# Forgetting attention: weights turned two pairs behind the scores, eight score buffers over the residual rows, copies split three to one

## The diff under test

- TensorE's order becomes: the scores of pair p, the turning of pair p-2, the weighing of pair p-3.
- The SBUF rows of scores go from four to eight. They are placed over the tile of the residual rows, whose reading back from DRAM moves from this stage to the latent attention's, two stages later.
- A group may be turned once the group two before it has been copied. The last group of each pair is copied by VectorE, all others (three of four, or one of two for pairs with up to 512 keys) by ScalarE.
- VectorE's order for each step is: take both units of pair p, copy the last group of pair p-2, normalise both units of pair p-1. ScalarE's order is: take out the result of pair p-4, copy the groups of pair p-2, the exponentials of pair p.

```diff
--- before.py
+++ after.py
@@ -678,11 +678,13 @@
 
 def mla_loads(nc, k, st, l):
 
-    wo_in, gain_in = st.sem("wo_in"), st.sem("gain_in")
+    wo_in, gain_in, x_back = st.sem("wo_in"), st.sem("gain_in"), st.sem("x_back")
 
     def sp_part(sp):
+        sp.dma_start(k.x[:], k.d_xs[:, :, :]).then_inc(x_back, 16)
         sp.dma_start(k.wo[:], k.w_out[bass.ds(l, 1)].rearrange("a (c p) n -> p (a c) n", p=P)).then_inc(wo_in, 16)
         sp.dma_start(k.gain[:], bc(k.norm_ffn[bass.ds(l, 1), :], P, D)).then_inc(gain_in, 16)
+        sp.wait_ge(x_back, 16)
         sp.wait_ge(wo_in, 16)
         sp.wait_ge(gain_in, 16)
 
@@ -847,51 +849,39 @@
     with Stage(nc) as st:
         scores, maxed, exped, inv, normed = st.sem("scores"), st.sem("maxed"), st.sem("exped"), st.sem("inv"), st.sem("normed")
         p_turned, pt_act, pt_dve = st.sem("p_turned"), st.sem("pt_act"), st.sem("pt_dve")
-        out_ready, out_took, x_back = st.sem("out_ready"), st.sem("out_took"), st.sem("x_back")
-        probs = st.sb("probs_fox", [P, 4, S])
+        out_ready, out_took = st.sem("out_ready"), st.sem("out_took")
+        probs = over_again(nc, "probs_fox", [P, 8, S], F32, k.x_end)
         pT = st.sb("pT_fox", [P, 4, T, P])
         nmax = st.sb("nmax_fox", [P, 4])
         total = st.sb("total_fox", [P, 4])
-        groups = []
-        for u in range(2 * N):
-            i = pairs[u // 2][0]
-            for b0 in range(0, i + 1, 4):
-                groups.append((u, b0, min(4, i + 1 - b0)))
-        ahead_of = lambda u: sum(g[0] < u for g in groups)
-
-        def emptied(eng, n):
-
-            if (n + 1) // 2:
-                eng.wait_ge(pt_act, (n + 1) // 2)
-            if n // 2:
-                eng.wait_ge(pt_dve, n // 2)
-
-        def empty(eng, unit, u, par):
-
-            for g in range(ahead_of(u), ahead_of(u + 1)):
-                if g % 2 != par:
-                    continue
-                _, b0, m = groups[g]
-                eng.wait_ge(p_turned, g + 1)
-                if u >= 4:
-
-                    eng.wait_ge(out_ready, u // 2 - 1)
-                src = k.ps[:, 4 + g % 2, 0:m * P].rearrange("p (b s) -> p b s", b=m)
-                dst = pT[:, u % 4, b0:b0 + m, :]
-                if par == 0:
-                    unit.activation(dst, src, ACT.Copy).then_inc(pt_act, 1)
-                else:
-                    unit.tensor_copy(dst, src).then_inc(pt_dve, 1)
+        groups, of_pair = [], []
+        for p, (i, _) in enumerate(pairs):
+            of_pair.append(len(groups))
+            for u in (2 * p, 2 * p + 1):
+                groups += [(u, b0, min(4, i + 1 - b0)) for b0 in range(0, i + 1, 4)]
+        of_pair.append(len(groups))
+        last_of_pair = {g - 1 for g in of_pair[1:]}
+
+        def emptied(eng, g):
+
+            by_dve = sum(n in last_of_pair for n in range(g + 1))
+            if g in last_of_pair:
+                eng.wait_ge(pt_dve, by_dve)
+            else:
+                eng.wait_ge(pt_act, g + 1 - by_dve)
+
+        def source(g):
+            m = groups[g][2]
+            return k.ps[:, 4 + g % 2, 0:m * P].rearrange("p (b s) -> p b s", b=m)
+
+        def target(g):
+            u, b0, m = groups[g]
+            return pT[:, u % 4, b0:b0 + m, :]
 
         def keys(u):
             return (pairs[u // 2][0] + 1) * P
 
         with nc.Block() as block:
-            @block.sync
-            def _(sp):
-                sp.dma_start(k.x[:], k.d_xs[:, :, :]).then_inc(x_back, 16)
-                sp.wait_ge(x_back, 16)
-
             @block.tensor
             def _(pe):
                 def score(p):
@@ -908,20 +898,22 @@
                         nc.tensor.matmul(k.ps[:, 2 * j + i // 4, (m - 1) * P:m * P], k.ident_b[:], k.mask_fox[:], start=False,
                                          stop=True, skip_group_check=True).then_inc(scores, 1)
 
-                def turn(u):
-                    pe.wait_ge(normed, u + 1)
-                    for g in range(ahead_of(u), ahead_of(u + 1)):
-                        _, b0, m = groups[g]
+                def turn(p):
+                    for g in range(of_pair[p], of_pair[p + 1]):
+                        u, b0, m = groups[g]
+                        if b0 == 0:
+                            pe.wait_ge(normed, u + 1)
                         if g >= 2:
-                            emptied(pe, g - 1)
+                            emptied(pe, g - 2)
                         for b in range(m):
                             last = nc.tensor.transpose(k.ps[:, 4 + g % 2, b * P:(b + 1) * P],
-                                                       probs[:, u % 4, (b0 + b) * P:(b0 + b + 1) * P], k.c("ident"))
+                                                       probs[:, u % 8, (b0 + b) * P:(b0 + b + 1) * P], k.c("ident"))
                         last.then_inc(p_turned, 1)
 
                 def weigh(p):
                     i, h = pairs[p]
-                    emptied(pe, ahead_of(2 * p + 2))
+                    emptied(pe, of_pair[p + 1] - 2)
+                    emptied(pe, of_pair[p + 1] - 1)
                     if p >= 2:
 
                         pe.wait_ge(out_took, p - 1)
@@ -931,41 +923,53 @@
                                                     pT[:, (2 * p + j) % 4, b, :], start=(b == 0), stop=(b == i))
                     last.then_inc(out_ready, 1)
 
-                score(0)
-                for p in range(N + 1):
-                    if p + 1 < N:
-                        score(p + 1)
+                for p in range(N + 3):
                     if p < N:
-                        turn(2 * p)
-                        turn(2 * p + 1)
-                    if p >= 1:
-                        weigh(p - 1)
+                        score(p)
+                    if 0 <= p - 2 < N:
+                        turn(p - 2)
+                    if 0 <= p - 3:
+                        weigh(p - 3)
 
             @block.scalar
             def _(act):
-                for u in range(2 * N + 4):
-                    if 2 <= u < 2 * N + 2:
-                        empty(act, nc.scalar, u - 2, 0)
-                    if u < 2 * N:
-                        act.wait_ge(maxed, u + 1)
-                        row = probs[:, u % 4, 0:keys(u)]
-                        nc.scalar.activation(row, row, ACT.Exp, bias=nmax[:, u % 4:u % 4 + 1], scale=-1.0,
-                                             accum_out=total[:, u % 4:u % 4 + 1]).then_inc(exped, 1)
-                    if u >= 4 and u % 2 == 0:
-                        p = u // 2 - 2
-                        i, h = pairs[p]
-                        act.wait_ge(out_ready, p + 1)
-                        nc.scalar.activation(k.yT[:, h // 2, i * P:(i + 1) * P], k.ps[:, 6 + p % 2, 0:P], ACT.Copy).then_inc(out_took, 1)
+                def exp(u):
+                    act.wait_ge(maxed, u + 1)
+                    row = probs[:, u % 8, 0:keys(u)]
+                    nc.scalar.activation(row, row, ACT.Exp, bias=nmax[:, u % 4:u % 4 + 1], scale=-1.0,
+                                         accum_out=total[:, u % 4:u % 4 + 1]).then_inc(exped, 1)
+
+                def empty(p):
+                    if p >= 2:
+
+                        act.wait_ge(out_ready, p - 1)
+                    for g in range(of_pair[p], of_pair[p + 1] - 1):
+                        act.wait_ge(p_turned, g + 1)
+                        nc.scalar.activation(target(g), source(g), ACT.Copy).then_inc(pt_act, 1)
+
+                def take_out(p):
+                    i, h = pairs[p]
+                    act.wait_ge(out_ready, p + 1)
+                    nc.scalar.activation(k.yT[:, h // 2, i * P:(i + 1) * P], k.ps[:, 6 + p % 2, 0:P], ACT.Copy).then_inc(out_took, 1)
+
+                for p in range(N + 4):
+                    if 0 <= p - 4:
+                        take_out(p - 4)
+                    if 0 <= p - 2 < N:
+                        empty(p - 2)
+                    if p < N:
+                        exp(2 * p)
+                        exp(2 * p + 1)
 
             @block.vector
             def _(dve):
                 def take(u):
                     i, h = pairs[u // 2]
                     dve.wait_ge(scores, u + 1)
-                    if u >= 4:
-                        dve.wait_ge(p_turned, ahead_of(u - 3))
+                    if u >= 8:
+                        dve.wait_ge(p_turned, of_pair[u // 2 - 3])
                     src = k.ps[:, 2 * (u % 2):2 * (u % 2) + 2, :].rearrange("p b n -> p (b n)")[:, 0:keys(u)]
-                    nc.vector.tensor_tensor_reduce(probs[:, u % 4, 0:keys(u)], src, k.less[:, h + u % 2, 0:keys(u)], -1.0, 3.0e38,
+                    nc.vector.tensor_tensor_reduce(probs[:, u % 8, 0:keys(u)], src, k.less[:, h + u % 2, 0:keys(u)], -1.0, 3.0e38,
                                                    ALU.add, ALU.min, nmax[:, u % 4:u % 4 + 1]).then_inc(maxed, 1)
 
                 def normalise(u):
@@ -974,16 +978,26 @@
                     t = total[:, u % 4:u % 4 + 1]
```

(26 more changed lines are left out.)

## The computation

```python
def reference(x, ...):
    for l in range(DEPTH):                       # 2 layers
        proj = rms_norm(x, norm_mix[l]) @ w_in[l]
        p_a, p_b, p_c, p_d = jnp.split(proj, MIX_SPLITS, axis=-1)
        y = jnp.concatenate([short_conv_mixer(p_a, ...), forgetting_attention(p_b, ...),
                             ssd_mixer(p_c, ...), latent_attention(p_d, ...)], axis=-1)
        x = x + y @ w_out[l]
        x = x + hierarchical_moe(rms_norm(x, norm_ffn[l]), ...)
    return rms_norm(x, norm_final)

def forgetting_attention(p, forget_bias):
    q, k, v, f_logit = jnp.split(p, [GROUP_WIDTH, 2 * GROUP_WIDTH, 3 * GROUP_WIDTH], axis=-1)
    cum = jnp.cumsum(jax.nn.log_sigmoid(f_logit + forget_bias), axis=1).transpose(0, 2, 1)
    # for each block of 128 queries and each head:
    #   s = q k^T / 8 + (cum[query] - cum[key]), masked to key <= query
    #   out = softmax(s) @ v
```

## Where the time went without the edit

| | |
|---|---|
| median of 3 runs | 2169.48 us (2166.2 to 2170.97) |
| profiled execution | 2171.07 us, span 2169.2 us |
| mean granted clock of TensorE, share of full speed | 0.919 |
| busy share of the span: PE, PEld, DVE, ACT, POOL | 85%, 68%, 56%, 44%, 32% |
| forgetting attention, first layer | lines L905 to L968, from about 291 us |
| forgetting attention, second layer | the same lines, until about 1440 us |

### Profiler output for the unedited kernel

One profiled execution on the slowest core, in us unless ns is written; L12 is line 12 of the kernel. 1 busy time (PEld: TensorE's weight loads), 2 busy tenths in 40 slices (PEclk: granted clock), 3 DMA queues, 4 the chain that ended last, 5 costly groups with the idle time before them and its releaser, 6 DMA issues. The chain is left out here.

```text
span 2169.2 us, 27613 instructions
## 1 busy us (share of the span) xinstructions
PE 1834.5 (85%) x10160; PEld 1466.3 (68%) x10168; DVE 1217.6 (56%) x1816; ACT 951.5 (44%) x1439; POOL 697.3 (32%) x384
## 2 busy tenths in 40 slices
PE   5999987789993999998179999877889949999970
PEld 4888965656783777776068899465568837777750
DVE  4431246756436788886453202567573268888845
ACT  4212334345322777775142122443452237777741
POOL 2000000400001799997020000022000029999952
PEclk9999989889995999999689999899899959999985
DMA  6111120020005899995451111100200069999935
GB/s 237 40 58 40 40 117 1 1 88 1 30 39 199 296 365 376 370 366 206 167 161 39 59 40 60 78 1 1 88 2 39 39 233 356 372 364 362 360 124 242
DMA packets 123086, 328.49 MB, mean 151 GB/s; under 512 B 31032, under 2 KB 54840, under 8 KB 119360
## 3 DMA queue, kind: packets, MB, share of 16 engines
q1 hardware_dynamic: 104224, 293.04, 36.7%
q0 software_dynamic: 18720, 33.60, 4.2%
HBM read 306.61 MB, written 54.56 MB: 166 GB/s over the span
## 5 line engine op out<-in xcount | busy, mean ns | idle before, releaser
L2054 DVE TENSOR_TENSOR w_low<-w_raw,w_high 128x2048 fp32r<-128x2048 f32 x130 | 374.9, 2915 | 117.4 <-ACT w_high L1980 117.1
L1980 ACT ACTIVATE w_high<-w_raw 128x2048 fp32r<-128x2048 f32 x192 | 363.0, 1914 | 49.3 <-DMA w_raw<-in_expert_w_up_dram 37.8
L1810 POOL TENSOR_TENSOR w_low<-w_raw,w_high 128x2048 fp32r<-128x2048 f32 x62 | 285.9, 4611 | 45.3 <-ACT w_high L1980 43.9
L1908 PE MATMUL banks<-w_high,xT_hi 128*128 128x512 f32 x512 | 215.5, 421 | 21.1 <-issue 14.6
L1178 POOL MEMSET Cg<- 128x512 f32 x2 | 1.1, 526 | 663.3 <-POOLq L163 663.3
L196 POOL TENSOR_SCALAR ssq<-ssq 128x1 f32<-128x1 f32 x56 | 18.0, 322 | 599.2 <-ACT over L1509 453.8
L1909 PE MATMUL banks<-w_high,xT_lo 128*128 128x512 f32 x512 | 205.3, 401 | 0.0
L1910 PE MATMUL banks<-w_low,xT_hi 128*128 128x512 f32 x512 | 205.1, 401 | 0.0
L439 PE MATMUL banks<-h_hi,w_hi 128*128 128x512 f32 x448 | 179.4, 400 | 7.7 <-DVE h_lo L562 7.7
L440 PE MATMUL banks<-h_lo,w_hi 128*128 128x512 f32 x448 | 177.7, 397 | 0.0
L441 PE MATMUL banks<-h_hi,w_lo 128*128 128x512 f32 x448 | 177.6, 396 | 0.0
(11 more groups left out here) (328 smaller groups left out, 4039.2 us busy)
## 6 DMA issues: line engine op xcount, KB each, us to landing
w_raw<-in_expert_w_gate_dram SPq DMA_DIRECT2D x128, 512.0 KB, 5.4
w_raw<-in_expert_w_up_dram SPq DMA_DIRECT2D x128, 512.0 KB, 13.6
w_raw<-in_expert_w_down_dram SPq DMA_DIRECT2D x64, 1024.0 KB, 15.9
w_ring<-in_w_in_dram SPq DMA_DIRECT2D x18, 1024.0 KB, 5.3
yg<-y_rows SPq DMA_DIRECT2D x16, 1024.0 KB, 7.2
x_saved<-x_res SPq DMA_DIRECT2D x8, 1024.0 KB, 11.1
x_res<-x_saved SPq DMA_DIRECT2D x2, 4096.0 KB, 12.8
wo<-in_w_out_dram SPq DMA_DIRECT2D x2, 4096.0 KB, 13.3
```

Source lines behind the costliest of these rows:

```text
L1810: nc.gpsimd.tensor_tensor(low[:, n % RAW, :], raw[:, n % RAW, :], high[n % HIGH][:], ALU.subtract).then_inc(low_pool, 1)
L1908: nc.tensor.matmul(out, hi, w_hi[:, :, c, :], start=(part == 0 and c == 0), stop=False)
L1980: nc.scalar.activation(high[n % HIGH][:], raw[:, n % RAW, :], ACT.Copy).then_inc(high_set, 1)
L2054: nc.vector.tensor_tensor(low[:, n % RAW, :], raw[:, n % RAW, :], high[n % HIGH][:], ALU.subtract).then_inc(low_dve, 1)
```

## On the chip

The edit saved 1.6% of the run time.

| | before | after |
|---|---|---|
| median of 4 runs each | 2170.22 us | 2134.06 us |
| ratio of the times, 95% interval | | 0.9837 (0.9817 to 0.9858) |
| profiled execution | 2171.07 us, span 2169.2 us | 2134.18 us, span 2132.4 us |
| busy PE, PEld, DVE, ACT, POOL | 85%, 68%, 56%, 44%, 32% | 85%, 69%, 57%, 45%, 33% |
| forgetting attention, layer 1 and 2 | 83.7 and 85.6 us | 68.0 and 68.1 us |

The kernel became 1.6% faster, 36 us, where 16 us had been forecast. The two stages in which the forgetting attention runs are 15.6 and 17.5 us shorter, 33.1 us in all. TensorE's share of busy time over the whole span is 85% in both kernels, so that number shows nothing of it.

The account below looks back on a forecast made before the run. In the forgetting attention a ring of waits between TensorE and VectorE was the bound, no engine being full; 16 x (0.93 - 0.35) = 9 us a layer, 18 us for both, less 2 us for the clock, gave 2153 us, range 2145 to 2163.

Parts of the forecast that it names:

- the ring: Forgetting attention: TensorE and VectorE wait for each other; TensorE waits 0.93 us per pair for the normalised row, which goes.
- the clock: Forgetting attention: TensorE, running denser, gets a lower clock, for which 2 us are taken off the gain.
- TensorE as the new limit: Forgetting attention after the change: TensorE bounds each step, about 4.5 us of work at 768 keys; VectorE and ScalarE stay below.
- The waits given back: Turning through two banks: the third group waits for ScalarE's copies, put at 0.35 us on each of 16 pairs.
- The size of the removed idle time: First layer's forgetting attention: TensorE's wait ahead of the turning, 14.9 us for 16 pairs, 0.93 us each, goes.
- The moved read at no cost: Residual rows' read moves to a stage much longer than the transfer, at no cost.

## Looking back

### Why the prediction was wrong: the ring was read rightly, the clock with the wrong sign and the gain too small

The main cause of the measured outcome is that TensorE no longer waits for a row that is normalised after its own latest scores. The two attention stages fell from 83.7 and 85.6 us to 68.0 and 68.1 us, 33.1 us of the 36.8 us between the two spans. The 14.9 and 14.3 us that TensorE waited for normalised rows in the two layers are gone. With only the buffers and the moved read the kernel took 2165.8 us beside 2165.1 us for the kernel before; with the whole change but the old split of the copies 2132.4 us; with the whole change and the transfer put back into the stage 2132.2 us; with the turning only one pair behind 2241.5 us, with 32.1 us of that wait in each stage. So the new order of the engines with its two-pair lag carries the gain; read and split add nothing that these runs can show, and the eight buffers are what the lag was laid out on. What the lag would give under VectorE's old order, or with four buffers, no run shows.

The prediction said 2153 us, a gain of 16 us: per layer 14.9 us of waits removed and 5.6 us of new waits given back, and 2 us lost in all to a lower clock.

- **The ring, and TensorE as the new limit: right.** After the change TensorE is busy 61.1 of 68.0 us and goes from scores to turning to weighing to scores with one gap in a step.
- **The waits given back: right in place, and in sum partly by luck.** Forecast were 5.6 us a layer, as 0.35 us on each of 16 pairs, ahead of a pair's third group, which waits for ScalarE's copy of the first. Measured were 4.8 us there, but as 0.4 to 0.7 us on each of the last eight pairs alone. The prediction itself had said that pairs up to 512 keys hardly wait, and had put 0.3 to 0.5 us on the others, which would have been 2.4 to 4 us. Another 1.7 us stand ahead of scores in the earliest pairs, where 0.5 us stood before.
- **The clock: wrong in sign, and the largest single error.** The forecast took 2 us off because TensorE would run denser; no run shows such a loss. In the kernel before, TensorE ran at 1.2 GHz for 13.7 and 20.5 us in the two layers, and in the changed one for 6.8 us in each. In pairs of layers with the same order, each microsecond at 1.2 GHz cost 0.29 to 0.33 us. By these prices 20.5 us less of it over both layers is about 6.4 us gained, an estimate, 8.4 us from the forecast's 2 us lost. The forecast had treated density as a load that pulls the clock down; the granted share of 1.00 late in the old stage gave no reason for that, and the changed kernel is at 1.00 there too, with TensorE busy 91% instead of 78% of the time. Why the stretch became shorter stays open. It begins in the earliest pairs in both kernels, and TensorE was busy for 88% of it in the first layer of either. One and the same order had stretches of different length in its two layers: 13.7 and 20.5 us in the old one, 10.2 and 20.5 us with only buffers and read moved, 6.8 us and none in the new one with the transfer put back. The Trainium skill, "TensorE: Matmul & The Clock Gate", Part 1, section "What's actually happening", has it that "activity releases the throttle". The trace agrees in so far as the clock came back each time while TensorE was at work, but no run varied the density alone.
- **The size of the removed idle time: too small.** The forecast's 14.9 us was the idle total of one row of the turning, which covers 130 of the layer's 144 turned blocks and holds 13.9 us for normalised rows and 0.9 us for another reason; over the whole stage the wait for normalised rows alone happens to be 14.9 us too. TensorE's whole idle time, stage length less busy time, was 17.7 and 17.1 us, and 6.9 us are left in each layer: 21.0 us removed in all where 18 was forecast. In the old tail alone, two further waits of 0.9 us, on other lines or for another reason, went with the ring.
- **Busy time at the same clock: not in the sum.** What remains of the 33.1 us after 21.0 us of idle time and 6.4 us for the clock, 5.7 us, is less busy time for the same work. The turning of 1024 keys for two heads took 1.04 + 1.32 us before, in rows parted by a wait of 1.25 us, and 1.09 + 1.06 us after, parted by 0.66 us. Matmul ends are modelled in the trace and the clock's part is an estimate, so this term is what is left over, not a cost that was measured by itself.
- **The rest: not explained by the change.** The rest of the span, all other stages together, differs by 3.6 us. It differs by more between two of the other kernels, which change nothing there against the changed kernel (1994.4 us with only buffers and read moved, 2002.1 us with the changed kernel and the transfer put back). Beside the 13 later runs of the kernel before, the two kernels that keep the new order with its lag were 33 us faster, close to what the two stages show.
- **The moved read at no cost: right.** With the read moved and the eight buffers, and nothing else, the ratio was 1.0006 (0.9994 to 1.0019).

In short, of the 20 us between the forecast gain and the measured one, about 8.4 us are the clock and about 8.7 us idle and busy time of the ring taken too small; the rest lies outside the two stages. The first two are split by the estimated price of the clock; their sum, 17.1 us, is measured.

### What to carry to other kernels

When engines wait for each other in a ring, write down which instruction each wait ends on, and place the consumer far enough behind that its input was made a whole step earlier; then check with the same rows which wait comes next (here a 0.6 us wait for a copy, once in a step). Size the gain by stage length less busy time of the engine that will bind, not by the largest waits row alone. And before putting a price on the clock, find in the profile the stretch where it was low and what two layers with stretches of different length cost: here the denser order had the shorter stretch at 1.2 GHz, and nothing in the old stage spoke for a longer one.

### What the runs showed of the hardware

- The stretch at 1.2 GHz near the start of the stage is not fixed by the order. With the same order and no transfer beside it, it took 10.2 us in one layer and 20.5 us in the other; in the changed order it was 6.8 us in five stages of three kernels and none in a sixth. It began 2 to 3.5 us after the stage's first instruction in both kernels, and behind it TensorE stayed at 2.4 GHz, also in the old order, where it was busy only 78% of the time with waits of about 1 us. What ended it sooner or later was not taken apart.
- A 4 MB read into SBUF beside this attention, at 63 to 65 GB/s over the stage, changed neither the stage's time (68.0 us with and without, where the clock was the same) nor TensorE's busy time (61.1 us in both).
- Half the clock cost 0.29 to 0.33 us for each microsecond in which it held. In the new order about 7 us of it made TensorE's busy time 61.06 - 58.69 = 2.4 us longer and its idle time 0.3 us shorter; why the busy time grows by less than half the stretch was not taken apart.
